# Depthwise convolution taps on sixteen 32x32 tiles of TensorE instead of four 64x64 tiles, in a two-layer decoder kernel

### Which function is being tuned?

```python
def conv_module(u, state, w_in, b_in, w_dw, b_dw, ln_g, ln_b, w_out, b_out):
    a = u @ w_in + b_in
    glu = a[..., :D_MODEL] * jax.nn.sigmoid(a[..., D_MODEL:])
    xin = jnp.concatenate([state.astype(glu.dtype), glu], axis=1)
    y = lax.conv_general_dilated(xin, w_dw[:, None, :], window_strides=(1,), padding='VALID',
                                 dimension_numbers=('NWC', 'WIO', 'NWC'),
                                 feature_group_count=D_MODEL) + b_dw      # 31 taps, each channel by itself
    ...
    z = jax.nn.silu(yn).astype(u.dtype) @ w_out + b_out
    return z, xin[:, -(CONV_WIDTH - 1):]

def channel_and_ple(h, p_i, g_pre, g_post, w_ff_in, w_ff_out, w_pg, w_pp):
    u = rmsnorm(h, g_pre)
    f = jnp.square(jax.nn.relu(u @ w_ff_in)) @ w_ff_out
    h = h + rmsnorm(f, g_post)
    return h + jax.nn.sigmoid(h @ w_pg) * (p_i @ w_pp)
```

### What does the change do?

Four things. (1) TensorE takes 20 to 28 taps of a chunk instead of 16 to 22, in groups of four; the diagonals are 32x32, and tap r of a group reads a copy turned by 32r partitions, so that 16 tiles are in use. The three turned copies are written by transfers within on-chip memory, and so are three turned copies of the tap weights. Each chunk uses four PSUM banks, and there is one set of them instead of two; VectorE adds four banks to its sum instead of two. (2) The copies of the state columns move into VectorE's first chunk, the mask copies behind its last. (3) In the opening the prompt rows come first, the transposes use eight banks without reuse, and the first weight split comes earlier. (4) The squares of the residual ahead of an MLP are made by ScalarE and added by VectorE in the first quarter of the MLP, not by GpSimd beside the residual pass.

```diff
-TAPS = (16, 16, 16, 16, 16, 16, 20, 22)
+TURNS = 4
+TAPS = (20, 20, 20, 20, 20, 20, 24, 28)
...
-        N_DG = 8
+        N_DG = 16
+        TAP_SETS = 4 // TURNS
+        def tap_bank(c, r):
+            return 4 + TURNS * (c % TAP_SETS) + r
 
         def taps_pe(pe, c):
 
-            pe.wait_ge(S["crossed"], 2 * c + 2)
+            pe.wait_ge(turned[c % 2], 32 * (TURNS - 1) * (c // 2 + 1))
             pe.wait_ge(S["tap_used"], c + 1)
-            h, n = c % 2, TAPS[c]
-            for j in range(0, n, 2):
-                pe.wait_ge(S["diag_ready"], FIRST[c] + j + 2)
-                for k, x in ((j, XIN[:, c, :]), (j + 1, XSW[:, h, :])):
-                    for row in range(2):
-                        r, q = slice(row * HD, row * HD + HD), (row + k) % 2
-                        m = pe.matmul(PS[q * HD:q * HD + HD, 4 + 2 * h + k % 2, :], DG[r, (FIRST[c] + k) % N_DG, :], x[r, k:k + SEQ],
-                                      start=k < 2, stop=k >= n - 2)
-                m.then_inc(S["diag_used"], 2)
+            n = TAPS[c]
+            for j in range(0, n, TURNS):
+                pe.wait_ge(S["diag_ready"], FIRST[c] + j + TURNS)
+                for r in range(TURNS):
+                    k = j + r
+                    x = XT[r - 1][:, c % 2, k:k + SEQ] if r else XIN[:, c, k:k + SEQ]
+                    for row in range(TURNS):
+                        i, q = slice(row * TW, row * TW + TW), (row + r) % TURNS
+                        m = pe.matmul(PS[q * TW:q * TW + TW, tap_bank(c, r), :], DG[i, (FIRST[c] + k) % N_DG, :], x[i],
+                                      start=j == 0, stop=j == n - TURNS)
+                m.then_inc(S["diag_used"], TURNS)
             pe.drain().then_inc(S["tap_full"], 1)
 
-        def crossed_act(act, c):
-
-            act.wait_ge(S["glu_used"], c + 3)
-            for row in range(2):
-                act.activation(XSW[(1 - row) * HD:(2 - row) * HD, c % 2, :], XIN[row * HD:row * HD + HD, c, 0:XP], ACT.Copy)\
-                    .then_inc(S["crossed"], 1)
+        def turn_loads(sp, dst, x, done):
+
+            for r in range(1, TURNS):
+                n = P - r * TW
+                sp.dma_start(dst(r)[0:n], x[r * TW:P]).then_inc(done, 16)
+                sp.dma_start(dst(r)[n:P], x[0:r * TW]).then_inc(done, 16)
...
-        def residual_act(act, L, gnext, nr, nx, squares, nq=0):
+        def residual_act(act, L, gnext, nr, nx):
...
-        def residual_pool(pool, L, nq):
-
-            for c in range(NC):
-                pool.wait_ge(S["rsq_ready"], 8 * nq + c + 1)
-                if c == 0:
-                    L(pool.tensor_copy(QV[:, :], TMP[0][:, :]), S["rsq_used"])
-                else:
-                    L(pool.tensor_tensor(QV[:, :], QV[:, :], TMP[c % 2][:, :], ALU.add), S["rsq_used"])
-
+        def rsq_act(act, L, l, c):
+
+            if c >= 2:
+                act.wait_ge(S["rsq_used"], 7 * l + c - 1)
+            L(act.activation((RS if c else QV)[:, :], R[:, c, :], ACT.Square), S["rsq_ready"], wait=False)
+
+        def rsq_dve(dve, L, l, c):
+            dve.wait_ge(S["rsq_ready"], 8 * l + c + 1)
+            L(dve.tensor_tensor(QV[:, :], QV[:, :], RS[:, :], ALU.add), S["rsq_used"])
...
         def ffn_act(act, L, l, s0, b0, nx, nr, nsq, nstd, last):
             h0 = 32 * l
-            act.wait_ge(S["rsq_used"], 8 * (l + 1))
-            def quarter(q, square=None):
+            def quarter(q, square=None, squares=False):
                 for j in range(8):
                     s = s0 + j + 1
+                    if squares:
+                        rsq_act(act, L, l, j)
                     split_hi(act, q * 8 + s, s % 2, q * 4 + s // 2, q * 16 + (b0 + 2 * j))
...
+                    for u in range(NC):
+                        sp.wait_ge(S["glu_used"], u + 3)
+                        turn_loads(sp, lambda r: XT[r - 1][:, u % 2, :], XIN[:, u, 0:XP], turned[u % 2])
...
+            for tt in range(QT):
                 pe.wait_ge(ld_x[tt], 16)
-                if tt >= 2:
-                    pe.wait_ge(S["r_rows"], tt)
-                    pe.wait_ge(S["r_act"], tt - 1)
                 for h in range(2):
                     for c in range(4):
-                        m = pe.transpose(PS[:, 2 * (tt % 2) + h, c * P:(c + 1) * P], XTOK[:, tt, (4 * h + c) * P:(4 * h + c + 1) * P], ID)
+                        m = pe.transpose(PS[:, 2 * tt + h, c * P:(c + 1) * P], XTOK[:, tt, (4 * h + c) * P:(4 * h + c + 1) * P], ID)
...
+                if c == 0:
+                    state_columns()
                 products(c)
                 if c:
                     add_pe(c - 1, 0)
                 products_sum(c)
                 if c:
-                    add_pe(c - 1, 1)
+                    for k in range(1, TURNS):
+                        add_pe(c - 1, k)
                 products_bias(c)
```

More of the change, by code:

```diff
@@ L187, in trunk @@
         (PTOK,), e = over(g_at, ("ple_tok", [P, NTT, PLE], F32))
[L188 to L191, removed]
+        (CST_OUT,), e = over(e, ("conv_state_rows", [32, 2, D], F32))
         assert e <= end_at
+        TW = P // TURNS
+        (WDS, DG, IDT), e = over(g_at, ("w_dw_turned", [P, TURNS - 1, NC, 32], F32), ("tap_diag", [P, 16, TW], F32), ("ident_tile", [P, TW], F32))
+        assert e <= end_at
+        XT = [at(f"conv_in_turned{r}", [P, 2, XP], F32, start) for r, start in zip(range(1, TURNS), (t_at + 4 * 2176, p_at, p_at + 4352))]
         XW = 260
@@ L297, in trunk @@
             "t_full", "t_exp", "pv_full", "o_used")}
+        turned = [sem(f"turned{i}") for i in range(2)]
         ld_x = [sem(f"ld_x{t}") for t in range(NTT)]
@@ L412, in pe_linear @@
                     pe_block(pe, (s0 + j) % 2, mb, b0 + 2 * j + mb, s0 + j, mb, XH, XL, None, 0)
-        N_DG = 8
+        N_DG = 16
         FIRST = [sum(TAPS[:c]) for c in range(NC)]
-        assert all(t % 2 == 0 for t in TAPS)
+        TAP_SETS = 4 // TURNS
+        assert all(t % TURNS == 0 for t in TAPS)
+        def tap_bank(c, r):
+            return 4 + TURNS * (c % TAP_SETS) + r
         def taps_pe(pe, c):
-            pe.wait_ge(S["crossed"], 2 * c + 2)
+            pe.wait_ge(turned[c % 2], 32 * (TURNS - 1) * (c // 2 + 1))
@@ L534, in residual_dve @@
                     low(c - 2)
-        def residual_act(act, L, gnext, nr, nx, squares, nq=0):
+        def residual_act(act, L, gnext, nr, nx):
             for c in range(NC):
                 act.wait_ge(S["r_ready"], 8 * nr + c + 1)
-                if gnext is None:
-                    L(act.activation(XH[:, c, :], R[:, c, :], ACT.Copy), S["xh_ready"], wait=False)
-                else:
[L543 to L547, removed]
-        def residual_pool(pool, L, nq):
-            for c in range(NC):
-                pool.wait_ge(S["rsq_ready"], 8 * nq + c + 1)
-                if c == 0:
-                    L(pool.tensor_copy(QV[:, :], TMP[0][:, :]), S["rsq_used"])
-                else:
-                    L(pool.tensor_tensor(QV[:, :], QV[:, :], TMP[c % 2][:, :], ALU.add), S["rsq_used"])
+                scale = {} if gnext is None else {"scale": vec(gnext + c)}
+                L(act.activation(XH[:, c, :], R[:, c, :], ACT.Copy, **scale), S["xh_ready"], wait=False)
+        def rsq_act(act, L, l, c):
[5 more added lines that the diff above has]
+            L(dve.tensor_tensor(QV[:, :], QV[:, :], RS[:, :], ALU.add), S["rsq_used"])
         def ffn_pe(pe, l, s0, b0, nx, nsq, m):
@@ L586, in ffn_pe @@
                     outer(q, j)
-            pe.wait_ge(S["rsq_used"], 8 * (l + 1))
+            pe.wait_ge(S["rsq_used"], 7 * (l + 1))
             pe.wait_ge(S["ple_lo"], 3 * (l + 1))
@@ L655, in quarter @@
                             square(2 * (j - 5) + mb)
-            quarter(0)
+            quarter(0, squares=True)
             act.wait_ge(S["ple_full"], l + 1)
@@ L717, in quarter @@
                     split_lo(dve, q * 8 + (s0 + j + 1), (s0 + j + 1) % 2)
+                    if first and j:
+                        rsq_dve(dve, L, l, j)
                     if sums and j > 4:
@@ L1849, in _ @@
                         sp.dma_start(first[:, 1, k:k + 4], src(0, 1)[:, k:k + 4]).then_inc(w_raw[0], 16)
+                    sp.dma_start(WDT[:, :], a["conv_w_dw"][0]).then_inc(S["ld_wdt"], 16)
+                    slab(src, 1, 1, 1, wait=False)
                     sp.dma_start(STT[:, :, :], a["state_conv"][0].rearrange("(h b) j d -> (b j) h d", h=2)).then_inc(S["ld_state"], 16)
-                    slab(src, 1, 1, 1, wait=False)
                     sp.dma_start(CST[:, P:C_ALL], a["consts"][:, P:C_ALL]).then_inc(S["ld_const"], 16)
-                    with sp.Fori(1, n // 2) as i:
-                        for h in range(2):
-                            slab(src, i * 2 + h, i * 2 + h, h)
+                    slab(src, 2, 2, 0)
+                    sp.wait_ge(S["bank_free"], 2)
+                    sp.wait_ge(S["st_full"], 4)
+                    turn_loads(sp, lambda r: WDS[:, r - 1], WDW, S["tap_weights"])
```

(187 more changed lines are left out.)

43 lines of the change are left out of this document (14 added, 29 removed).

### Where does the old version spend its time?

The page is one execution under the profiler, slowest core; times in us unless marked ns, Lnnn a source line. Parts: engine busy times, 40 slices in busy tenths (PEclk is TensorE's granted clock), DMA queues, the critical chain, the costliest instruction groups (busy, mean ns, idle before and its releaser), DMA issues.

```text
span 1773.8 us, 30544 instructions
## 1 busy us (share of the span) xinstructions
PE 1659.7 (94%) x12839; PEld 1500.2 (85%) x12839; DVE 837.6 (47%) x1060; ACT 656.8 (37%) x1107; POOL 122.8 (7%) x141
## 2 busy tenths in 40 slices
PE   6999896999999999979999869999969999999998
PEld 6776595999999999879999645555969999999998
DVE  5988537434243346533323455653274343434363
ACT  5434544313132324332213345665343131313242
POOL 1000002000000000010240041220020000000000
PEclk9999898999999999979989869999989999999999
DMA  7211330232222222212224600001312222222321
GB/s 226 79 51 49 101 92 28 96 96 72 96 94 81 86 95 70 74 54 73 70 72 121 218 1 1 1 14 43 101 47 75 94 87 82 93 95 72 96 72 51
DMA packets 150127, 138.25 MB, mean 78 GB/s; under 512 B 22594, under 2 KB 146962, under 8 KB 149807
## 3 DMA queue, kind: packets, MB, share of 16 engines
q1 hardware_dynamic: 148703, 129.76, 23.6%
q0 software_dynamic: 1280, 6.75, 1.2%
q10 hardware_dynamic: 32, 0.13, 0.0%
HBM read 130.79 MB, written 10.87 MB: 80 GB/s over the span
## 4 chain that ended last, share of the span: by engine, by line
PE 86%; DVE 7%; ACT 4%; issue 1%; POOL 1%; DMA 1%; DVEq 0%; SPq 0%; ACTq 0%; POOLq 0%
PE ps L377 61%; PE ps L429 3%; PE ps L1016 2%; PE ps L1507 2%; PE ps L867 2%; PE ps L866 2%; PE ps L868 2%; PE ps L1487 1%; PE ps L481 1%; PE ps L1489 1%; DVE tmp L526 1%; PE ps L1434 1%; DVE resid L531 1%; PE ps L1432 1%; DVE w_lo L362 1%
## 5 line engine op out<-in xcount | busy, mean ns | idle before, releaser
L377 PE MATMUL ps<-x_hi,w_hi 128*128 128x272 f32 x1920 | 409.0, 295 | 56.1 <-DVE x_lo L518 23.2
L377 PE MATMUL ps<-x_hi,w_lo 128*128 128x272 f32 x1920 | 403.2, 292 | 0.0
L377 PE MATMUL ps<-x_lo,w_hi 128*128 128x272 f32 x1920 | 402.3, 291 | 0.0
L377 PEld LDWEIGHTS ps<-x_hi,w_hi 128*128 128x128 f32 x1920 | 308.7, 193 | 68.6 <-issue 49.8
L362 DVE TENSOR_TENSOR w_lo<-w_raw,w_hi 128x2048 fp32r<-128x2048 f32 x101 | 233.8, 2315 | 163.1 <-ACT w_hi L357 160.9
L377 PEld LDWEIGHTS ps<-x_lo,w_hi 128*128 128x128 f32 x1920 | 308.4, 193 | 0.0
L377 PEld LDWEIGHTS ps<-x_hi,w_lo 128*128 128x128 f32 x1920 | 306.1, 192 | 0.0
L357 ACT ACTIVATE w_hi<-w_raw 128x2048 fp32r<-128x2048 f32 x101 | 192.6, 1907 | 250.9 <-PE ps L377 242.7
L377 PE MATMUL ps<-hid_hi,w_lo 128*128 128x272 f32 x1024 | 212.0, 288 | 0.0
L377 PE MATMUL ps<-hid_hi,w_hi 128*128 128x272 f32 x1024 | 211.7, 288 | 0.0
L377 PE MATMUL ps<-hid_lo,w_hi 128*128 128x272 f32 x1024 | 211.1, 288 | 0.0
(11 more groups left out here) (359 smaller groups left out, 2240.3 us busy)
## 6 DMA issues: line engine op xcount, KB each, us to landing
w_raw<-in_ffn_w_in SPq DMA_DIRECT2D x64, 512.0 KB, 4.6
w_raw<-in_ffn_w_out SPq DMA_DIRECT2D x64, 512.0 KB, 4.3
w_raw<-in_nsa_w_in SPq DMA_DIRECT2D x20, 512.0 KB, 4.2
w_raw<-in_ple_w_gate SPq DMA_DIRECT2D x16, 512.0 KB, 4.1
w_raw<-in_conv_w_in SPq DMA_DIRECT2D x15, 512.0 KB, 5.3
w_raw<-in_conv_w_out SPq DMA_DIRECT2D x8, 512.0 KB, 4.0
w_raw<-in_nsa_w_o SPq DMA_DIRECT2D x8, 512.0 KB, 4.9
x_tok<-in_x_prompt SPq DMA_DIRECT2D x4, 512.0 KB, 11.0
```

The lines of the kernel that those rows point to most:

```text
L377: m = pe.matmul(o_, w[par][:, wcols:wcols + P], x[:, k, c_], start=f, stop=l)
```

### What were the times without the change?

| what | before |
|---|---|
| median of three runs | 1771.96 us (1771.33 to 1773.63) |
| the profiled execution: time, span | 1775.42 us, 1773.8 us |
| PE busy | 1659.7 us (94%) |
| DVE busy | 837.6 us (47%) |
| ACT busy | 656.8 us (37%) |
| POOL busy | 122.8 us (7%) |
| chain that ended last | PE 86%, DVE 7%, ACT 4%, POOL 1%, DMA 1% |
| tap matmuls L429, two groups, 64x64 tiles | x276 and x276, 61.0 us busy each, mean 591 ns |
| VectorE taps L2191 | x102, 69.7 us |
| VectorE additions from PSUM L2215 | x16, 11.0 us, mean 686 ns |
| VectorE x_lo L518 (residual ahead of an MLP) | x16, 19.4 us, mean 1210 ns |
| granted clock in the profiled execution | 0.961 |

### What was expected?

TensorE was taken to bound the convolution stage, with VectorE close behind. From 1772 us, 11 (small tiles), 14 (squares) and 2 (opening) were taken off for 1745 us; predicted 1746 us, range 1736 to 1761.

### What happened to the run time?

Change in run time: -1.4%.

The changed kernel takes 1744.76 us (median of four, 1744.16 to 1750.39) against 1771.64 us, a ratio of 0.9855 with a 95% interval of 0.9832 to 0.9878. The total lies 1.2 us from the forecast.

What follows compares the result with a forecast made beforehand.

Steps and rivals of the forecast that it cites:

- the small tiles: Convolution: four taps on sixteen 32x32 tiles cost 0.88 us, twenty 4.4 us; net gain 11 us.
- the squares: Two residual passes ahead of the FFNs: without GpSimd sums TensorE's next slab starts about 7 us earlier, twice: 14 us.
- the opening: Start of the kernel: first weight split moved forward and eight banks instead of reused ones give about 2 us.
- loss for the state columns: Convolution, first chunk: the state columns moved there take 2 us back from the 12 us of six periods.
- The period of a chunk: Convolution: TensorE and VectorE need 17.0 us each and pace each other at about 17.5 us, against 19.6 us before.
- the shorter last taps: End of the convolution: the shorter last taps give 1 us.
- The strongest way to a slower kernel: Convolution: small tiles overlap only four at a time, 43 groups at 3.5 us, kernel about 1846 us; slower 0.04.
- The rival in which they overlap by half: Convolution: small tiles that overlap by half would land the kernel near 1767 us; no chance of its own given.

Runs made afterwards that it cites:

- large tiles: The changed kernel with 64x64 tiles, 16 to 22 taps on TensorE, two banks for each chunk in two sets: 1747.91 us, ratio to before 0.9868.

### Why was the prediction right in sum and wrong in two of its parts?

The forecast was 1746 us from three gains: 11 us by the small tiles, 14 us by taking the squares off GpSimd, 2 us by the opening. The kernel took 1744.8 us. Its 27 us are 20.7 to 21.5 us from the squares, 2.4 to 3.1 us from the small tiles and 2.7 us from the opening. The main cause of the result is the squares: with them alone put back on GpSimd the kernel took 1766.2 us, 21.5 us more and 0.997 of the time before. That the sum came out within 1.2 us is luck: the squares were put 7 us too low and the small tiles 8 us too high.

| part | forecast | measured |
|---|---|---|
| squares | 14 us | 21.5 us (small tiles), 20.7 us (large tiles) |
| small tiles | 11 us | 3.1 us, or 2.4 us with the squares on GpSimd |
| opening, order of the copies and transfers | 2 us | 2.7 us |

The 3.1 and 2.4 us of the small tiles are differences of kernels whose intervals overlap. The parts are also not cut quite alike: the forecast's 11 us hold 2 us of loss for the state columns that VectorE copies in its first chunk, and the measured parts have that loss in the last row. Without it the forecast was 13 us for the small tiles.

**Squares: right in mechanism, too small in size.** The step was that a VectorE pass of 0.77 us takes 1.87 us while GpSimd adds squares, and that the weight split stood behind the last GpSimd sum. Without these sums every such pass takes 0.78 us, and the stretch from the start of the residual pass to TensorE's second weight slab fell from 29.2 to 20.7 us in both MLPs. That is 8.5 us each where 7 were forecast. The term that was missing is the clock: TensorE waited 3.8 us for the second slab with the sums on GpSimd and 1.4 us without. After the longer wait it ran 10 us at a granted clock of 0.85 (0.75 in the second MLP), a mix of 1.2 and 2.4 GHz, and after the shorter one at 1.00, which is 1.4 and 2.3 us for the same 672 product records. Such a wait was paid twice, and the forecast counted it once.

The Trainium skill, page "SBUF — State Buffer", section "SBUF: two separate sides", says that GpSimd and a VectorE instruction with two inputs in SBUF take their shared pair of ports as an exclusive lock for a whole instruction. The trace agrees: such a VectorE pass took 1.87 us beside a GpSimd sum of 1.75 us, and 0.77 us without one.

**Small tiles: the sixteen tiles do run side by side.** The step was that four taps on sixteen tiles cost what two did on four, 0.88 us. The first group of a chunk takes just that. The later ones take 1.07 us, and twenty taps took 5.46 us instead of the forecast 4.4. With 256 of the 512 columns a group took 0.65 us, so 0.22 us of each group are fixed; what they are stays open. The period of a chunk came to 18.0 us, not 17.5. At the last chunk the single set of four PSUM banks held TensorE up for 4.2 us, until VectorE had added four banks; this wait was not in the forecast, which had only a gain of 1 us from the shorter last taps. With small tiles the taps ended 7.8 us earlier than with large ones where the squares were on GpSimd (178.18 against 185.98 us) and 9.2 us earlier where they were not (178.83 against 188.03 us), not 13.

The Trainium skill, page "TensorE: Matmul & The Clock Gate", section "Measured speedup vs the span model", gives 10.6 times for sixteen tiles, not sixteen times. The trace here also stays below the full factor: 1.07 us for four taps where two took 0.88 us. The Trainium skill, page "TensorEngine Tiling (Array Packing)", section "PSUM Bottleneck", says that tiling speeds up TensorE but not the emptying of PSUM. That agrees too: one of VectorE's additions from PSUM took 0.69 us before and after, and twice as many banks made 21.9 us of 11.0.

**What the small tiles lost outside the convolution.** No step of the forecast looked at code that the change leaves alone. With small tiles TensorE was without work for 4.0 us where its loop in the second MLP goes to its second pass, 3.3 us of them with nothing to wait for that the profile shows, and then ran at a lower granted clock (0.77 over the 15 us around the wait). This was seen in all three kernels profiled with small tiles and the loop, and in none of the three with large tiles and the loop. In the second MLP's stretch to the end, with the same 3518 matmul records, the instruction queue moved 31 packets instead of 21. With TensorE's loop written out the kernel took 1739.0 us, 5.8 us less, and the wait was gone; the same edit with large tiles gave 0.8 us (1747.1 against 1747.9 us). So the wait belongs to this loop in kernels with the small tiles. With TensorE's loop there written out the small tiles are worth 8.1 us (1739.0 against 1747.1 us), close to what they give in the convolution. Why the loop waits was not shown. That the 824 more matmul records of the small tiles shift its place in the instruction stream is argued; the loop of the first MLP, with the same code, has no such wait, and with the loop written out the queue moved 28 packets without a wait.

**Opening: right in size, by luck in part.** In the changed kernel the first input product starts 6.1 us earlier (19.7 against 25.8 us). With only the opening, the order of the copies and the transfers changed, it started 6.7 us earlier, the taps ended 4.4 us earlier and the whole kernel gained 2.7 us (0.9976 to 0.9995 of before). Waits at the first chunk, where VectorE now copies the state columns and the diagonals start late, take part of it. The 4.4 us are of one profiled execution and the 2.7 us of medians, whose single runs spread over 6 us; the difference was not followed.

The strongest way to a slower kernel, small tiles that overlap only four at a time, did not come about: a group would have taken 3.5 us. The rival in which they overlap by half did not either, though the group's 1.07 us lie a little on its side.

### What carries over to other kernels?

Price each part of a change by itself and measure it by itself: here two errors of 7 and 8 us cancelled, and the part named first gave no more than about 3 us. A helper engine that slows the critical one can cost more than its work is worth: 14 sums of 1.5 to 1.8 us and 2 copies on GpSimd cost 21 us, and the same sums on VectorE under TensorE's products cost nothing that shows. When TensorE's instruction count grows, look at every loop behind the change for waits by "issue", and write such a loop out to see what it costs.

### What was not expected of the hardware?

- A loop that is unchanged began to wait when the small tiles came in ahead of it: 4.0 us without work at the second pass, 5.8 us in the time, with 6 packets on the instruction queue in 60 us where 1 was before.
- A group of four taps on sixteen 32x32 tiles has a fixed part of 0.22 us, at 256 and at 512 columns alike, from the second group on. The group of two taps on four 64x64 tiles shows next to none (16 taps in 7.03 us).
- Behind a wait of TensorE of 3.8 us the granted clock of the next 10 us was 0.75 to 0.86 (both MLPs of three kernels), behind one of 1.3 to 1.4 us it was 1.00 (both MLPs of two kernels).
